# Rotary halves kept apart: query and key columns reordered at the weight cast, rotation by two products on VectorE

## The chip, the cores and the metric

The kernel runs on one core of one Trainium2 chip. The metric is the device time of one execution in microseconds (us), the median of several runs. Times and counts below come from the runs and from one execution taken by the hardware profiler.

## What is computed

One inference step through two decoder layers for a prompt of 1024 tokens and eight samples of one token each, 1032 columns in all. The model is 1024 wide, heads are 64 wide. Layer 0 mixes three dilated attentions of eight heads; layer 1 attends with sixteen query heads to a key and value of two heads. Each layer ends in a feed-forward block of width 2816 with a short convolution. The part that the change touches is how queries and keys come to be: projection, a norm per head, and rotary embedding.

```python
def rms_norm(x, g):
    xf = x.astype(jnp.float32)
    y = xf * lax.rsqrt(jnp.mean(xf * xf, axis=-1, keepdims=True) + EPS)
    return (y * g.astype(jnp.float32)).astype(x.dtype)

def rope(x, pos):
    ...
    x1, x2 = xf[..., :half], xf[..., half:]
    return jnp.concatenate([x1 * cos - x2 * sin, x2 * cos + x1 * sin], axis=-1).astype(x.dtype)

    qkv = (hn @ w_in).reshape(n, T, 3, N_GROUPS, A_HEADS, HEAD_DIM)
    for g, (window, dil) in enumerate(A_GROUPS):
        q = rope(rms_norm(qkv[:, :, 0, g], q_g[g]), pos)
        k = rope(rms_norm(qkv[:, :, 1, g], k_g[g]), pos)
        v = qkv[:, :, 2, g]
```

## The kernel before

**Layout.** Activations lie with features on the 128 partitions and the 1032 tokens along the free axis, cut into three thirds of 344 columns. A projection works chunk by chunk: a chunk is 128 output features, which are two heads of 64, one under the other. A weight unit holds the 1024 x 128 block of one chunk as 128 partitions x 1024.

**Products.** Float32 values are split into a high and a low part of a reduced type (fp32r). `product` (lines 370 to 372) multiplies one 128 x 128 block with a third in three matmuls: high x high, high x low, low x high. Eight blocks make a third, so a third of a chunk is 24 of these matmuls and a chunk 72.

**Weights.** Units go through a ring of three slots. SyncE loads a unit into `w_raw` (line 324), ScalarE casts it to `w_hi` (`split_hi`, line 335), GpSimd subtracts to get `w_lo` (`split_lo`, line 345). `split_hi` waits until the unit has landed and until TensorE is done with the slot. In layer 1 GpSimd scales the raw unit by the norm's gain first (line 354). The next load into a slot waits until the subtraction of the unit that lies in it is done.

**First projection** (layer 0): 36 chunks, of which 0 to 23 are queries and keys and 24 to 35 values. A small helper, `proj_a`, gives the order of every engine: chunk after chunk, third after third, with the follow-up work of the chunk before woven in. For a query or key third it is:

- TensorE: 24 matmuls of the next chunk (`proj_main`), then four small ones for this chunk (`proj_aux`, lines 855 and 856): the rotation matrix times the high and low part of the chunk into bank 1 of `aux`, and a matrix of ones per head times the high and low part of the squares into bank 0.
- ScalarE (`proj_evac`): waits for the third and for `chunk_out` of the same third of the chunk before; then the square (line 867), a copy times the gain (868), a cast of the square to its high part (870). `proj_stat`: Ln of the sums of squares (878), then Exp (880), which give the inverse root. Before the first third of chunk n it casts the weight unit n + 2.
- VectorE (`proj_split`): a cast of the chunk to its high part (886), its low part (888), and the low part of the squares (891). `proj_dve`: chunk times cosine (905), the rotated chunk out of PSUM times sine (907), their sum (910), and that times the inverse root into `outb` (913), which raises `chunk_out`. There are two buffers `outb`, and the first third waits until the store before the last has read its one.
- SyncE (`proj_a_sp`, from line 1000): in step n it issues the load of unit n + 3 and then the store of chunk n (`store_chunk`, line 998) to `scratch` in DRAM. So the load of unit n + 4 stands on its queue behind the store of chunk n.

```python
sp.wait_ge(chunk_out, 3 * c + 3)
sp.dma_start(to, outb[k]).then_inc(stored[k], 16)
```

A store moves 128 partitions x 1032 columns of float32, one row of `scratch` for each partition. Values are copied to `outb` and stored in the same way. After chunk 24 SyncE loads the sample columns of all queries and keys from `scratch` (`sample_cols_sp`, line 2626), once their stores are done; TensorE turns them into rows (`sample_rows_pe`, line 2671), which is in TensorE's order behind the third of chunk 25. Attention later reads `scratch`.

**Second projection** (layer 1): one key chunk, one value chunk, eight query chunks, with the same helpers (`proj_b_pe`, `proj_b_act`, `proj_b_dve`, `proj_b_sp`, lines 1023 to 1089). There SyncE issues the load of unit n + 4 ahead of the store of chunk n.

**Constants.** `gains_sp` (line 477) loads the per-head gains with eight small DMAs at the start, each gain row laid twice for the two heads. `head_ops` holds the ones and the rotation matrix, `rope` the cosines and sines.

Of the kernel before, what the change touches and what calls it, by code (L numbers as in the profile page):

```python
# [20 lines left out]
F32 = mybir.dt.float32  # L21
F32R = mybir.dt.float32r
# [42 lines left out]
C_ID, C_ONES, C_E64, C_E128, C_BLK, C_ROT = 0, 128, 256, 264, 272, 400  # L65
C_MASK = 528
# [6 lines left out]
def shape_constants():  # L73
# [24 lines left out]
    c[:, C_SIN:C_SIN + T] = np.sin(ang.astype(np.float64))  # L98
# [14 lines left out]
def build(nc, a, outs):  # L113
    with ExitStack() as ctx:
# [16 lines left out]
        head_ops = sb("head_ops", [P, 2, P], F32R)  # L131
# [22 lines left out]
        blk, rot = head_ops[:, 0, :], head_ops[:, 1, :]  # L154
# [42 lines left out]
        qg_split = sem("qg_split")  # L197
        aux_split = sem("aux_split")
        ssq_ready = sem("ssq_ready")
        rot_ready = sem("rot_ready")  # L200
        ln_done = sem("ln_done")
        r_ready = sem("r_ready")
        rot_used = sem("rot_used")
# [122 lines left out]

        def split_hi(act, u0, m=0, i=0):
# [6 lines left out]
            act.wait_ge(w_used, u - RING + 1)  # L334
            act.copy(w_hi[:, slot, :], w_raw[:, slot, :]).then_inc(hi_ready, 1)  # L335
# [169 lines left out]
        GAINS_IN = 16 * 9  # L505
        mask_stage, op_stage, head_rows, norm_rows = carve((NTILE + 1) * 1024, 7 * P, 2 * P, P, P)[1:]
# [81 lines left out]
        def conv_tables_pe(pe, n):  # L588

            l, part = divmod(n, 3)  # L590
            if n == 0:
                pe.wait_ge(conv_in, NORM_GAINS_IN + 16 * 2 * 4)
                pe.wait_ge(ln_done, 3 * Q_B)
                pe.wait_ge(rot_used, 3 * Q_B)
# [91 lines left out]
        def rows_in_dve(v):  # L686
# [18 lines left out]
            v.tensor_copy(head_ops[:].rearrange("p a n -> p (a n)"), op_stage).then_inc(const_set, 1)  # L705
# [108 lines left out]
        sq_hi, qg_hi, sq_lo, qg_lo = f_hi[:, 0, :], f_hi[:, 1, :], f_lo[:, 0, :], f_lo[:, 1, :]  # L814
# [2231 lines left out]
```

## Time and profile before

| | |
|---|---|
| Time, median of three runs | 2808.58 us (2805.2 to 2811.67) |
| Time of the profiled execution | 2808.22 us, with a span of 2806.0 us |
| Mean granted clock of TensorE in it | 0.964 |
| Stores of chunks | 46 of 516.0 KB |

The span is the time from the first to the last recorded instruction; what lies around it is 2.2 us. In the rows below an engine's busy time can overlap from one instruction to the next: matmuls are pipelined, so two that follow each other start closer together than either lasts. PE is TensorE, PEld its weight loads, DVE is VectorE, ACT ScalarE, POOL GpSimd, SPq the queue of SyncE. L913 is line 913 of the kernel. `arena` is one large buffer in which `outb`, the chunk, the squares and other scratch space lie, and `f_hi`, `f_lo` hold the split chunk and squares. The granted clock is a share of TensorE's full speed; 1.00 is the higher of its two levels, 2.4 GHz.

### The profile page before, as it was taken

The numbers are of one execution on the slowest core, as the hardware profiler recorded it, in microseconds if no ns is written. First come the engines' busy times: TensorE is split into PE (matmuls) and PEld (weight loads), VectorE is DVE, ScalarE is ACT, GpSimd is POOL, SyncE is SP. The second block draws the span as 40 slices with busy tenths as digits, with TensorE's granted clock in tenths as the row PEclk, the third lists the DMA queues.
The fourth block names the chain that finished last, engine by engine and source line by source line (L and its number), as shares of the span: only waits on it lengthen the run. The fifth ranks groups of instructions, "written<-read, shape, count | busy, mean of one in ns | idle before, by whom it ended". The sixth has DMA issues, their size and how long they took to land.

```text
span 2806.0 us, 45967 instructions
## 1 busy us (share of the span) xinstructions
PE 2672.6 (95%) x17542; PEld 2616.1 (93%) x17542; DVE 1771.0 (63%) x2794; ACT 986.6 (35%) x1868; POOL 731.4 (26%) x359
## 2 busy tenths in 40 slices
PE   7999999799989999999999979898999999999998
PEld 6999989799889999999999969798999999999998
DVE  6778836355636666666666768892356666666665
ACT  5666632466523111111111245782221111222112
POOL 2111112234332222222222243471222222222221
PEclk8999999887889999999999989898999999999999
DMA  3222257454333434444344112443633433334342
GB/s 117 84 82 75 78 154 237 143 159 146 101 89 79 90 88 92 88 86 88 87 87 88 49 38 86 156 158 104 124 88 86 86 86 86 86 86 86 86 87 72
DMA packets 226897, 279.90 MB, mean 100 GB/s; under 512 B 29922, under 2 KB 198250, under 8 KB 224706
## 3 DMA queue, kind: packets, MB, share of 16 engines
q1 hardware_dynamic: 226786, 278.41, 39.1%
q8 instruction: 71, 1.16, 0.2%
q14 instruction: 40, 0.33, 0.0%
HBM read 242.10 MB, written 125.67 MB: 131 GB/s over the span
## 4 chain that ended last, share of the span: by engine, by line
PE 83%; DVE 7%; issue 5%; ACT 3%; DMA 1%; POOL 1%; SPq 1%; DVEq 0%; ACTq 0%; POOLq 0%
PE acc L370 23%; PE acc L372 22%; PE acc L371 22%; PE aux L2008 2%; PE aux L2479 2%; PE acc L1975 2%; PE acc L1932 2%; PE aux L856 1%; PE aux L855 1%; PE acc L1966 1%; PE acc L2466 1%; DVE arena L1426 1%; PE acc L2449 1%; DVE arena L1445 1%; DVE f_lo L1447 1%
## 5 line engine op out<-in xcount | busy, mean ns | idle before, releaser
L370 PE MATMUL acc<-xh,w_hi 128*128 128x344 f32 x3504 | 1130.1, 323 | 19.1 <-DVE xl L756 7.1
L372 PE MATMUL acc<-xh,w_lo 128*128 128x344 f32 x3504 | 1122.8, 320 | 0.0
L371 PE MATMUL acc<-xl,w_hi 128*128 128x344 f32 x3504 | 1122.7, 320 | 0.0
L345 POOL TENSOR_TENSOR w_lo<-w_raw,w_hi 128x1024 fp32r<-128x1024 f32 x190 | 491.7, 2593 | 1726.1 <-ACT w_hi L335 1726.1
L370 PEld LDWEIGHTS acc<-xh,w_hi 128*128 128x128 f32 x3504 | 662.0, 189 | 24.5 <-issue 13.9
L371 PEld LDWEIGHTS acc<-xl,w_hi 128*128 128x128 f32 x3504 | 661.8, 189 | 0.2
L372 PEld LDWEIGHTS acc<-xh,w_lo 128*128 128x128 f32 x3504 | 661.8, 189 | 0.0
L1109 DVE TENSOR_TENSOR hT<-hT,acc 128x1032 f32<-128x1032 f32 x192 | 235.7, 1229 | 412.5 <-PE acc L372 412.5
L335 ACT CAST w_hi<-w_raw 128x1024 fp32r<-128x1024 f32 x190 | 197.5, 1050 | 562.0 <-PE acc L372 520.1
L370 PE MATMUL acc<-f_hi,w_hi 128*128 128x344 f32 x1056 | 340.6, 323 | 20.4 <-DVE f_lo L1447 15.5
L372 PE MATMUL acc<-f_hi,w_lo 128*128 128x344 f32 x1056 | 338.2, 320 | 0.0
L371 PE MATMUL acc<-f_lo,w_hi 128*128 128x344 f32 x1056 | 337.1, 319 | 0.0
L1426 DVE TENSOR_TENSOR arena<-arena,rinv 128x1032 f32<-128x1032 f32 x86 | 144.1, 1675 | 165.6 <-ACT arena L1338 150.9
L1338 ACT COPY arena<-acc 128x1032 f32<-128x1032 f32 x84 | 85.8, 1022 | 428.0 <-PE acc L372 428.0
L1428 DVE TENSOR_SCALAR arena<-arena,cw 128x1032 f32<-128x1032 f32 x86 | 225.8, 2626 | 15.8 <-DVE arena L1426 15.6
L370 PEld LDWEIGHTS acc<-f_hi,w_hi 128*128 128x128 f32 x1056 | 198.3, 188 | 28.2 <-issue 21.1
L372 PEld LDWEIGHTS acc<-f_hi,w_lo 128*128 128x128 f32 x1056 | 198.3, 188 | 0.0
L371 PEld LDWEIGHTS acc<-f_lo,w_hi 128*128 128x128 f32 x1056 | 198.1, 188 | 0.0
L1346 ACT CAST f_hi<-arena 128x1032 fp32r<-128x1032 f32 x42 | 44.3, 1055 | 279.0 <-DVE arena L1445 279.0
L1431 DVE SCALAR_TENSOR_TENSOR arena<-arena,cw 128x1024 f32<-128x1024 f32 x86 | 110.5, 1285 | 4.9
L1435 DVE SCALAR_TENSOR_TENSOR arena<-arena,cw 128x1024 f32<-128x1024 f32 x86 | 110.4, 1284 | 0.2
L2263 ACT ACTIVATE arena<-arena 128x128 f32<-128x128 f32 (+1 forms) x192 | 84.5, 443 | 46.0 <-DVE arena L2100 46.0
(326 smaller groups left out, 3155.3 us busy)
## 6 DMA issues: line engine op xcount, KB each, us to landing
out_a_w_sample<-in_cache_a_kv_w SPq DMA_DIRECT2D x23, 2848.0 KB
w_raw<-in_ffn_w_up SPq DMA_DIRECT2D x88, 512.0 KB, 3.8
scratch<-arena SPq DMA_DIRECT2D x46, 516.0 KB, 3.2
w_raw<-in_ffn_w_down SPq DMA_DIRECT2D x44, 512.0 KB, 3.5
w_raw<-in_a_w_in SPq DMA_DIRECT2D x36, 512.0 KB, 4.3
out_a_w_sample<-in_cache_a_kv_w SPq DMA_DIRECT2D x8, 2044.0 KB
w_hi<-scratch SPq DMA_DIRECT2D x17, 512.0 KB, 4.1
w_lo<-scratch SPq DMA_DIRECT2D x16, 512.0 KB, 5.9
```

Source lines behind the costliest of these rows:

```text
L335: act.copy(w_hi[:, slot, :], w_raw[:, slot, :]).then_inc(hi_ready, 1)
L345: pool.tensor_tensor(w_lo[:, slot, :], w_raw[:, slot, :], w_hi[:, slot, :].bitcast(F32), ALU.subtract).then_inc(lo_ready, 1)
L370: pe.matmul(out, whi, ahi, start=first, stop=False)
L371: pe.matmul(out, whi, alo, start=False, stop=False)
L372: return pe.matmul(out, wlo, ahi, start=False, stop=last)
L1109: v.tensor_tensor(thirds(hT[:, n, :]), thirds(hT[:, n, :]), acc_set(k), ALU.add).then_inc(h_added, 1)
L1338: act.copy(thirds(u_ext[which][:, 2:U1]), acc_set(k)).then_inc(up_evac, 1)
L1426: v.tensor_tensor(u[:, 2:U1], u[:, 2:U1], rinv[:], ALU.mult).then_inc(u_scaled, 1)
L1428: v.tensor_scalar(c[:, 0:T], u[:, 2:U1], w[2], w[3], ALU.mult, ALU.add).then_inc(conv_step, 1)
L1431: v.scalar_tensor_tensor(c[:, 0:SEQ], u[:, 1:SEQ + 1], w[1], c[:, 0:SEQ], ALU.mult, ALU.add) \
L1435: v.scalar_tensor_tensor(c[:, 0:SEQ], u[:, 0:SEQ], w[0], c[:, 0:SEQ], ALU.mult, ALU.add) \
L2263: act.activation(y, y, ACT.Exp, bias=stat_col(i, g, 0, h, t), scale=-1.0, accum_out=stat_col(i, g, 1, h, t)).then_inc(DA.exped, 1)
```

## The change

- **Order of columns.** A query or key chunk now has on its 128 partitions the first halves of both heads (2 x 32) and then the second halves of both heads (2 x 32). This is made where the weight unit is split: the cast on ScalarE and the subtraction on GpSimd become two instructions each, of 128 x 512, that read runs of 32 columns and write them in the new order. The value units keep one of 128 x 1024.
- **Rotation.** The rotated chunk is the other half of the partitions. Two products on VectorE, of 64 partitions each, read the other 64 partitions of the chunk and of the sines (whose sign now differs by half) and write to these 64. The rotation matrix, its matmuls, the bank of `aux`, the split of the chunk into high and low parts and its semaphores go. The matrix of ones follows the new order.
- **Store.** `scratch` keeps its layout, so a query or key chunk is put back into order by the store: two DMAs of 64 partitions, the first halves and the second halves, each with a DRAM side of two blocks (the heads) of 32 rows. Value chunks are stored in two DMAs too, of 64 plain rows each. Every count of `stored` doubles.
- **Gains.** Sixteen small DMAs where there were eight, by halves.
- **GpSimd's loop** over units 2 to 30 of the first projection is cut in two at unit 24.

```diff
@@ -76,10 +77,7 @@
     c[:, C_ONES:C_ONES + P] = 1.0
-    c[:, C_BLK:C_BLK + P] = i[:, None] // HD == i[None, :] // HD
-    for m in range(P):
-        half = m % HD < HD // 2
-        c[m + HD // 2 if half else m - HD // 2, C_ROT + m] = -1.0 if half else 1.0
+    c[:, C_BLK:C_BLK + P] = i[:, None] // QUART % 2 == i[None, :] // QUART % 2
     c[:, C_E64:C_E64 + NS] = i[:, None] % NS == np.arange(NS)
@@ -95,7 +93,7 @@
     c[:, C_COS:C_COS + T] = np.cos(ang.astype(np.float64))
-    c[:, C_SIN:C_SIN + T] = np.sin(ang.astype(np.float64))
+    c[:, C_SIN:C_SIN + T] = np.where(i[:, None] < HD, 1.0, -1.0) * np.sin(ang.astype(np.float64))
     return c
@@ -324,6 +318,19 @@
+        def by_halves(u0):
+
+            return U_QKV <= u0 < U_QKV + 24 or u0 == U_KV or U_BQ <= u0 < U_BOUT
+
+        def half_cols(w, f, turned):
+
+            if turned:
+                return w.rearrange("p (k f x) -> p f k x", k=KC, f=2)[:, f]
+            return w.rearrange("p (k h f d) -> p f k h d", k=KC, h=2, f=2)[:, f]
+
+        def as_heads(w):
+            return w.rearrange("p k (h d) -> p k h d", h=2)
+
         def split_hi(act, u0, m=0, i=0):
@@ -332,6 +339,11 @@
             act.wait_ge(w_used, u - RING + 1)
+            if by_halves(u0):
+                act.copy(as_heads(half_cols(w_hi[:, slot, :], 0, True)), half_cols(w_raw[:, slot, :], 0, False))
+                act.copy(as_heads(half_cols(w_hi[:, slot, :], 1, True)), half_cols(w_raw[:, slot, :], 1, False)) \
+                    .then_inc(hi_ready, 1)
+                return
             act.copy(w_hi[:, slot, :], w_raw[:, slot, :]).then_inc(hi_ready, 1)
@@ -342,6 +354,13 @@
             pool.wait_ge(hi_ready, u + 1)
+            if by_halves(u0):
+                for f in range(2):
+                    ins = pool.tensor_tensor(as_heads(half_cols(w_lo[:, slot, :], f, True)),
+                                             half_cols(w_raw[:, slot, :], f, False),
+                                             as_heads(half_cols(w_hi[:, slot, :].bitcast(F32), f, True)), ALU.subtract)
+                ins.then_inc(lo_ready, 1)
+                return
             pool.tensor_tensor(w_lo[:, slot, :], w_raw[:, slot, :], w_hi[:, slot, :].bitcast(F32),
@@ -480,8 +499,10 @@
                     [(36, 1, a["b_k_norm_g"]), (38, 8, a["b_q_norm_g"][0])]:
-                sp.dma_start(head_rows[c0:c0 + n, :].rearrange("c (h d) -> c h d", h=2),
-                             g.unsqueeze(0).unsqueeze(0).to_broadcast([n, 2, HD])).then_inc(tab_in, 16)
+                rows = head_rows[c0:c0 + n, :].rearrange("c (f h d) -> c f h d", f=2, h=2)
+                halves = g.rearrange("(f d) -> f d", f=2)
+                for f in range(2):
+                    sp.dma_start(rows[:, f], halves[f:f + 1].unsqueeze(0).to_broadcast([n, 2, QUART])).then_inc(tab_in, 16)
             sp.dma_start(neg_sink[:], a["b_sinks"][0].unsqueeze(0).to_broadcast([P, 2 * B_CHUNKS])).then_inc(const_in, 16)
@@ -847,14 +867,11 @@
-            for bank, m, hi, lo, n, used, ready in (
-                    (1, rot, qg_hi, qg_lo, 1, rot_used, rot_ready),
-                    (0, blk, sq_hi, sq_lo, 2, ln_done, ssq_ready)):
-                pe.wait_ge(aux_split, 2 * (3 * q + t) + n)
-                pe.wait_ge(used, 3 * q + t)
-                pe.matmul(aux[:, bank, 0:TH], m, third(hi, t), start=True, stop=False)
-                pe.matmul(aux[:, bank, 0:TH], m, third(lo, t), start=False, stop=True) \
-                    .then_inc(ready, 1)
+            n = 3 * q + t
+            pe.wait_ge(sq_lo_ready, n + 1)
+            pe.wait_ge(ln_done, n)
+            pe.matmul(aux[:, 0, 0:TH], blk[:], third(sq_hi, t), start=True, stop=False)
+            pe.matmul(aux[:, 0, 0:TH], blk[:], third(sq_lo, t), start=False, stop=True).then_inc(ssq_ready, 1)
@@ -883,19 +900,15 @@
             v.wait_ge(acc_evac, 3 * c + t + 1)
-            v.tensor_copy(third(qg_hi, t), third(qg, t)).then_inc(qg_split, 1)
-            v.wait_ge(qg_split, n + 1)
-            v.tensor_tensor(third(qg_lo, t), third(qg, t), third(qg_hi, t).bitcast(F32), ALU.subtract) \
-                .then_inc(aux_split, 1)
             v.wait_ge(sq_split, n + 1)
             v.tensor_tensor(third(sq_lo, t), third(sq_p, t), third(sq_hi, t).bitcast(F32), ALU.subtract) \
-                .then_inc(aux_split, 1)
+                .then_inc(sq_lo_ready, 1)
...
             if t == 0:
-                v.wait_ge(stored[k], 8 * (c - k) - 16)
+                v.wait_ge(stored[k], 16 * (c - k) - 32)
             if q is None:
@@ -903,12 +916,13 @@
             v.tensor_tensor(s1, third(qg, t), third(rope[:, 0, :], t), ALU.mult).then_inc(qk_step, 1)
-            v.wait_ge(rot_ready, 3 * q + t + 1)
-            v.tensor_tensor(s2, aux[:, 1, 0:TH], third(rope[:, 1, :], t), ALU.mult).then_inc(rot_used, 1)
-            v.wait_ge(qk_step, 2 * n + 1)
-            v.wait_ge(rot_used, 3 * q + t + 1)
+            for f in range(2):
+                other = slice(HD - HD * f, P - HD * f)
+                ins = v.tensor_tensor(s2[HD * f:HD * f + HD], third(qg, t)[other], third(rope[:, 1, :], t)[other], ALU.mult)
+            ins.then_inc(qk_step, 1)
+            v.wait_ge(qk_step, 3 * n + 2)
             v.tensor_tensor(s1, s1, s2, ALU.add).then_inc(qk_step, 1)
-            v.wait_ge(qk_step, 2 * n + 2)
+            v.wait_ge(qk_step, 3 * n + 3)
             v.wait_ge(r_ready, 3 * q + t + 1)
@@ -993,15 +1007,17 @@
-        def store_chunk(sp, c, k, to):
+        def store_chunk(sp, c, k, to, turned):
             sp.wait_ge(chunk_out, 3 * c + 3)
-            sp.dma_start(to, outb[k]).then_inc(stored[k], 16)
+            rows = to.rearrange("(h f d) t -> f h d t", h=2, f=2) if turned else to.rearrange("(f x) t -> f x t", f=2)
+            for f in range(2):
+                sp.dma_start(rows[f], outb[k][HD * f:HD * f + HD, :]).then_inc(stored[k], 16)
...
                     load(sp, wcols(w_in, e + 3 + BODY * i), U_QKV + 3 + e, BODY, i)
-                    store_chunk(sp, CH + e + BODY * i, e % 2, scratch[e + BODY * i])
+                    store_chunk(sp, CH + e + BODY * i, e % 2, scratch[e + BODY * i], True)
             for n in range(24, A_CHUNKS):
@@ -1084,7 +1100,7 @@
                     first_queries_sp(sp)
-                store_chunk(sp, CH_B + n, n % 2, scratch[A_CHUNKS + n])
+                store_chunk(sp, CH_B + n, n % 2, scratch[A_CHUNKS + n], n != 1)
                 if n == 6:
@@ -2950,7 +2965,8 @@
             rows_in_pool(pool)
-            units_pool(pool, U_QKV + 2, U_QKV + FIRST_SPLIT + 2)
+            units_pool(pool, U_QKV + 2, U_QKV + 24)
+            units_pool(pool, U_QKV + 24, U_QKV + FIRST_SPLIT + 2)
             split_a_lo(pool, 0, "k")
```

## Rows read from the trace of the kernel before

**Rows 1.** The page: busy time of each engine, share of the span, instructions.

```profile
PE 2672.6 (95%) x17542; PEld 2616.1 (93%) x17542; DVE 1771.0 (63%) x2794; ACT 986.6 (35%) x1868; POOL 731.4 (26%) x359
```

**Rows 2.** Three stretches: busy time of each engine, granted clock, DMA share, GB/s.

```profile
140.00:190.00 50.00, 50.00 (x319) 50.00 (x319) 39.70 (x79) 30.96 (x61) 9.97 (x4) 1.00 0.25 74
1646.00:1700.00 54.00, 48.01 (x301) 47.20 (x301) 37.07 (x55) 25.53 (x49) 24.19 (x12) 1.00 0.19 59
1700.00:1750.00 50.00, 50.00 (x319) 50.00 (x318) 45.00 (x84) 31.11 (x63) 13.25 (x7) 1.00 0.26 79
```

**Rows 3.** Timeline of TensorE: start in us, duration, line, operation, out<-in.

```profile
196.87 0.31 PE L855 MATMUL aux<-f_hi,head_ops 128*128 128x344 f32 x1
...
197.50 0.32 PE L370 MATMUL acc<-xh,w_hi 128*128 128x344 f32 x1
```

**Rows 4.** Timeline of the other engines over one chunk; in brackets idle time before.

```profile
190.04 0.52 DVE L913 TENSOR_TENSOR arena<-arena 128x344 f32<-128x344 f32 x1 [0.35 <-ACT arena L880]
...
190.73 0.34 SPq L998 DMA_DIRECT2D scratch<-arena  x1
...
191.32 0.40 SPq L324 DMA_DIRECT2D w_raw<-in_a_w_in  x1
...
195.57 1.06 ACT L335 CAST w_hi<-w_raw 128x1024 fp32r<-128x1024 f32 x1 [1.21 <-DMA w_raw<-in_a_w_in]
...
196.53 0.45 ACT L867 ACTIVATE arena<-acc 128x344 f32<-128x344 f32 x1
...
196.71 2.42 POOL L345 TENSOR_TENSOR w_lo<-w_raw,w_hi 128x1024 fp32r<-128x1024 f32 x1 [10.82 <-ACT w_hi L335]
...
197.38 0.52 DVE L907 TENSOR_TENSOR arena<-aux,rope 128x344 f32<-128x344 f32 x1 [0.74 <-PE aux L856]
...
197.84 0.54 ACT L878 ACTIVATE arena<-aux,eps 128x344 f32<-128x344 f32 x1
...
198.00 1.50 DVE L910 TENSOR_TENSOR arena<-arena 128x344 f32<-128x344 f32 x1
...
199.53 0.52 DVE L913 TENSOR_TENSOR arena<-arena 128x344 f32<-128x344 f32 x1
...
200.08 0.46 ACT L867 ACTIVATE arena<-acc 128x344 f32<-128x344 f32 x1 [1.17 <-DVE arena L913]
...
202.10 0.55 ACT L878 ACTIVATE arena<-aux,eps 128x344 f32<-128x344 f32 x1 [0.60 <-PE aux L856]
...
203.28 0.52 DVE L913 TENSOR_TENSOR arena<-arena 128x344 f32<-128x344 f32 x1 [0.36 <-ACT arena L880]
```

**Rows 5.** DMA issues of the whole span: count, KB each, median us to landing.

```profile
w_raw<-in_ffn_w_up SPq DMA_DIRECT2D x88, 512.0 KB, 3.8
scratch<-arena SPq DMA_DIRECT2D x46, 516.0 KB, 3.2
...
cst<-in_consts SPq DMA_DIRECT2D x1, 136.0 KB, 2.2
```

**Rows 6.** Groups by form: busy us, mean ns of one, idle us before, releaser.

```profile
L2332 POOL TENSOR_TENSOR arena<-arena,rinv 128x512 f32<-128x512 f32 x8 | 10.0, 1270 | 5.6 <-DVE rinv L2192 5.6
...
L2250 POOL TENSOR_TENSOR xl<-w_lo,xh 128x512 fp32r<-128x512 f32 x8 | 11.8, 1497 | 13.2 <-ACT xh L2242 13.2
...
L2275 ACT CAST xh<-arena 128x512 fp32r<-128x512 f32 x8 | 4.6, 614 | 14.6 <-POOL arena L2332 14.6
...
L2242 ACT CAST xh<-w_lo 128x512 fp32r<-128x512 f32 x8 | 8.6, 1129 | 0.0
```

**Rows 7.** Timeline of SyncE's queue; last, a wait: us, how often, longest.

```profile
376.08 0.34 SPq L998 DMA_DIRECT2D scratch<-arena  x1
...
379.30 0.39 SPq L2626 DMA_DIRECT2D u_tail<-scratch  x1
...
PE aux L2671 <- DMA u_tail<-scratch: 6.7, 1, 6.7
```

**Rows 8.** Timeline of GpSimd and VectorE in the second projection.

```profile
1712.98 2.17 POOL L354 TENSOR_TENSOR w_raw<-w_raw,norm_g 128x1024 f32<-128x1024 f32 x1
...
1713.32 2.03 DVE L886 CAST f_hi<-arena 128x344 fp32r<-128x344 f32 x1
```

More of the change, by code:

```diff
@@ L62 @@
 U_END = U_FFN1 + FFN_UNITS
-C_ID, C_ONES, C_E64, C_E128, C_BLK, C_ROT = 0, 128, 256, 264, 272, 400
-C_MASK = 528
+C_ID, C_ONES, C_E64, C_E128, C_BLK = 0, 128, 256, 264, 272
+C_MASK = 400
+QUART = HD // 2
 C_COS, C_SIN = C_MASK + 7 * P, C_MASK + 7 * P + T
@@ L130, in build @@
         cst = sb("cst", [P, C_BLK])
-        head_ops = sb("head_ops", [P, 2, P], F32R)
+        blk = sb("blk", [P, P], F32R)
         rope = sb("rope", [P, 2, T])
@@ L153, in build @@
         ones = cst[:, C_ONES:C_ONES + P]
-        blk, rot = head_ops[:, 0, :], head_ops[:, 1, :]
         def carve(*sizes):
@@ L196, in build @@
         sq_split = sem("sq_split")
-        qg_split = sem("qg_split")
-        aux_split = sem("aux_split")
+        sq_lo_ready = sem("sq_lo_ready")
         ssq_ready = sem("ssq_ready")
-        rot_ready = sem("rot_ready")
         ln_done = sem("ln_done")
         r_ready = sem("r_ready")
-        rot_used = sem("rot_used")
         qk_step = sem("qk_step")
@@ L504, in build @@
         CONSTS_IN = 16 * 3
-        GAINS_IN = 16 * 9
-        mask_stage, op_stage, head_rows, norm_rows = carve((NTILE + 1) * 1024, 7 * P, 2 * P, P, P)[1:]
+        GAINS_IN = 16 * 17
+        mask_stage, op_stage, head_rows, norm_rows = carve((NTILE + 1) * 1024, 7 * P, P, P, P)[1:]
         head_rows, norm_rows = head_rows[0:46], norm_rows[0:5 * KC]
@@ L593, in conv_tables_pe @@
                 pe.wait_ge(ln_done, 3 * Q_B)
-                pe.wait_ge(rot_used, 3 * Q_B)
                 pe.wait_ge(ZA.kt, 2 * NG)
@@ L704, in rows_in_dve @@
             v.tensor_copy(head_g[:], row_bank(("heads", 0, 0))[:, 0:46]).then_inc(gains_set, 1)
-            v.tensor_copy(head_ops[:].rearrange("p a n -> p (a n)"), op_stage).then_inc(const_set, 1)
+            v.tensor_copy(blk[:], op_stage).then_inc(const_set, 1)
             v.wait_ge(n_stat, 17)
@@ L813, in build @@
         outb = [ob0, ob1]
-        sq_hi, qg_hi, sq_lo, qg_lo = f_hi[:, 0, :], f_hi[:, 1, :], f_lo[:, 0, :], f_lo[:, 1, :]
+        sq_hi, sq_lo = f_hi[:, 0, :], f_lo[:, 0, :]
         def third(x, t):
@@ L1017, in proj_a_sp @@
                     sample_keys_sp(sp, 2 * (n - CONV_AT))
-                store_chunk(sp, CH + n, n % 2, scratch[n])
+                store_chunk(sp, CH + n, n % 2, scratch[n], False)
                 if n == 24:
@@ L1812, in first_loads_sp @@
             sp.wait_ge(chunk_out, 3 * (CH + 24))
-            sp.wait_ge(stored[0], 16 * 12)
-            sp.wait_ge(stored[1], 16 * 12)
+            sp.wait_ge(stored[0], 32 * 12)
+            sp.wait_ge(stored[1], 32 * 12)
             sp.dma_start(raw_a(0, "k"), rows_in_scratch(1, 0)).then_inc(DA.k_in[2], 16)
@@ L1818, in first_values_sp @@
         def first_values_sp(sp):
-            sp.wait_ge(stored[0], 16 * 13)
+            sp.wait_ge(stored[0], 32 * 13)
             sp.dma_start(raw_a(0, "v"), rows_in_scratch(2, 0)).then_inc(DA.v_in[0], 16)
@@ L1890, in attn_a_sp @@
                     for n in range(2):
-                        sp.wait_ge(stored[n], 16 * A_CHUNKS // 2)
+                        sp.wait_ge(stored[n], 32 * A_CHUNKS // 2)
                     sp.dma_start(s_vcols, scratch[24:A_CHUNKS, :, SEQ:T].rearrange("c p t -> p c t")).then_inc(ZA.cols, 16)
@@ L2134, in probs_a @@
                 for n in range(2):
-                    eng.wait_ge(stored[n], 16 * A_CHUNKS // 2)
+                    eng.wait_ge(stored[n], 32 * A_CHUNKS // 2)
             if u >= 2:
@@ L2360, in wait_stored_b @@
         def wait_stored_b(eng, n):
-            eng.wait_ge(stored[n % 2], 16 * ((A_CHUNKS + n) // 2 + 1))
+            eng.wait_ge(stored[n % 2], 32 * ((A_CHUNKS + n) // 2 + 1))
         def keys_b_sp(sp, kv, to):
@@ L2526, in attn_b_dve @@
                 if k in (0, 3):
-                    v_.wait_ge(stored[k % 2], 16 * 46 // 2)
+                    v_.wait_ge(stored[k % 2], 32 * 46 // 2)
                 if k < UNITS_B:
@@ L2624, in sample_cols_sp @@
             for n in range(2):
-                sp.wait_ge(stored[n], 16 * 12)
+                sp.wait_ge(stored[n], 32 * 12)
             sp.dma_start(s_cols, scratch[0:24, :, SEQ:T].rearrange("c p t -> p c t")).then_inc(ZA.cols, 16)
@@ L2666, in sample_rows_pe @@
                 pe.wait_ge(ln_done, 3 * Q_B)
-                pe.wait_ge(rot_used, 3 * Q_B)
             if n >= 2:
@@ L2920, in _ @@
             for k in range(2):
-                sp.wait_ge(stored[k], 16 * A_CHUNKS // 2)
+                sp.wait_ge(stored[k], 32 * A_CHUNKS // 2)
             attn_a_sp(sp)
```

## The prediction

> **What bounds the kernel now.** I read the page first: TensorE is busy 95% of the span [rows 1]. I then cut the span into stretches [rows 2]. In the projection of queries and keys, 140 to 190 us, TensorE is busy 50.00 of 50 us at a granted clock of 1.00, VectorE 39.70, ScalarE 30.96. In the second layer's projection it is full from 1700 to 1750, and loses 6 us of the 54 before that. So in both places TensorE sets the time, and a product taken off it looks like time gained.
>
> The next view is the order of time on TensorE [rows 3]: the four small products of a third (rotation twice, sum of squares twice) start at 196.87 and the next main product at 197.50, so one costs 0.63 / 4 = 0.157 us. A chunk of 84 products takes 13.24 us, line 913 to line 913 (190.04 to 203.28) [rows 4].
>
> The last view is the order of time on the other engines over one chunk [rows 4], and the reader is to see a ring in it. The last multiplication of a chunk (line 913, start 190.04) lets SyncE issue the store (190.73) and, behind it on the same queue, the load of a later weight unit (191.32). ScalarE has come to the cast of that unit and waits 1.21 us for the load (195.57). Only behind the cast comes the square of the next chunk (196.53), then in order the Ln of the second third (197.84), line 913 of that third (199.53), the next square (200.08), the Ln of the last third (202.10) and line 913 again (203.28), which releases the next store. The legs without waits are 0.69 + 0.59 + 4.25 + 0.96, then 1.31 (square to Ln) + 1.18 (Ln to 913), 0.55, and 1.31 + 1.18 again: 12.02 us. The chunk has 13.24. Of the 1.22 between, 0.51 is line 913 at 199.53 and not at 197.84 + 1.18, behind a line 910 that took 1.50 us while GpSimd ran; 0.71 is the last Ln, at 202.10 and not at 200.08 + 1.31, which waited for TensorE. So **TensorE is ahead of a second bound by 0.7 us a chunk**, and that bound holds a store and a load.
>
> **The change part by part.** *TensorE:* 24 + 9 chunks lose two products in each of 3 thirds, 198 in all, 198 x 0.157 = 31.1 us, of which 22.6 us are in the first projection (0.94 a chunk, leaving 78 products = 12.3 us) and 8.5 us in the second.
>
> *VectorE:* a third loses the cast of line 886, the subtraction of 888 and the product out of PSUM of line 907, and gains two products of 64 partitions from SBUF. These have as many columns as line 907, 0.52 us [rows 4], and I price each at that; the bounds are half of it and twice it. Seven instructions become six, on an engine that is 79% busy [rows 2]: no cost on the path. But GpSimd's subtraction (196.71 to 199.13) let line 907 through in 0.52 us and held line 910 until 199.50 [rows 4], and the new products read SBUF alone, as 910 does. In the ring this strikes only line 913 of the second third, by 0.2 us a chunk (0 to 0.6).
>
> *ScalarE and GpSimd:* the cast of 1.06 us becomes two of 512 columns. A dense one takes 0.614, a strided one 1.129 [rows 6]; runs of 32 columns are nearest to dense, so +0.1 us a chunk (bound +1.2). GpSimd's 2.42 becomes two of 1.27 (bound 1.5) [rows 6]; it is off the path, and delays only what is counted above.
>
> *The gains* take eight more small DMAs at the start. TensorE asks for them only behind the first third of chunk 0; cost 0, and 3 us (eight issues of about 0.4) if that cover is gone. The halved constants and dropped semaphores cost nothing.
>
> *The store.* It becomes two DMAs, both ahead of the load on SyncE's queue. The second issue costs 0.34 to 0.59 us, the spacing of rows 4, but the load waits in line behind the store's bytes anyway, so about 0.1. What matters is how the bytes travel. Of a query or key chunk each half now has 64 partitions on the SBUF side, and on the DRAM side two blocks (the heads) of 32 rows. Before, both sides count 128 rows. If a transfer is dealt out to the DMA engines along the outermost count of its sides, such a half has two shares, hence two engines instead of sixteen, and both halves the same two. No row of before shows a large transfer with so small an outer count, so I bound it. By landings, 136 KB take 2.2 us and 516 KB 3.2 [rows 5]: 380 KB per us over sixteen engines, 24.3 GB/s each; a chunk's 516 KB then take 1.36 us on sixteen and 10.9 on two, 9.5 more. By the queue: a load without a store ahead lands in 3.8 [rows 5], behind one it takes 0.59 + 4.25 from the store's issue, so the store holds it by 1.04; eight times that is 8.3, 7.3 more. By the share, 74 GB/s at 0.25 of sixteen engines [rows 2] is 18.5 GB/s each: 1.8 and 14.3, 12.5 more. I take **8.4 us**, between the two lower, since the share counts stores and loads that disturb each other; the ends 7.3 and 12.5 stay for the range, and nil if sixteen engines still share it. The load's part on those two engines stands in line behind all of this, and the cast waits for the whole load.
>
> The Trainium skill speaks against the change here (DMA: Bandwidth & Descriptors, Why a DMA increments its semaphore by 16 and not by 1): a DMA is dealt to the largest number of engines up to 16 that divides the outermost counts of both sides. By that rule these halves ride on two engines, those of the values (64 rows on both sides) on sixteen; no row of this case shows it.
>
> *First projection:* the ring becomes 12.0 + 0.1 + 0.2 + 8.4 = 20.7 us, far over TensorE's 12.3. Over the 23 steps from chunk 0 to chunk 23 that is 23 x (20.7 - 13.24) = +172 us.
>
> *Its end:* TensorE waits 6.7 us for the sample columns, whose load (379.30) waits for the last key chunk's store (376.08) [rows 7]: +8.4. The stores of the value chunks stay ahead of nothing but attention's first loads: +0.4.
>
> *Second projection:* the program issues a load one store earlier there, so it has a chunk more to hide in: 10.9 us of store in 13.2 us of chunk. GpSimd works more in it: line 354 of 2.17 us behind the subtraction, which held the cast of line 886 for 2.03 us [rows 8]. I take 0, between the 8.5 us of products saved and +10 us.
>
> The sum is 172 + 8.4 + 0.4 = +180 us on the profiled execution's own 2808.2 us: **2989 us**. The median of the runs, 2808.58, is 0.4 us higher, which is nothing here. About 0.2%, 5.6 us, is what a measurement can tell from no change.
>
> **The rivals.** *The half-stores still use sixteen engines (0.11).* For it: the bytes are the same, and nothing in the rows ties a store to two engines. Then the ring is 12.0 + 0.1 + 0.1 + 0.2 = 12.4, just above TensorE's 12.3, and the first projection gives 23 x 0.84 = 19 us; the second gives about 8; the two ends cost 0.8. That is 2808.2 - 26 = 2782, or 2771 if both stretches are TensorE's alone and the 6 us lost at the second one's start go too. It decides from the point where the store's bytes hold the load for less than 0.9 us more than now, the distance from 12.3 to 13.24: about ten engines.
>
> *Half the engines or half their rate (0.05).* If 64 partitions reach only half the ways into SBUF, a store takes 1.4 us more (1.36 doubled), the ring is 13.8, and 23 x 0.5 = 12 us are lost in the first stretch and about 8 won in the second: 2812, too near to call. The Trainium skill (SBUF — State Buffer, Door 1: The DMA port swizzle) says that 64 partitions reach 8 of 16 ports; by it alone the time would be this one.
>
> *Two engines, but dear casts.* If runs of 32 columns cost ScalarE what a stride costs, the ring gets 1.1 us more, +25 us: 3014. It lies inside the forecast's own range and has no chance of its own.
>
> **How the numbers follow.** Two engines have 0.84: the outermost counts of the two sides have nothing larger than 2 in common, and the sixteenfold sharing of before goes with equal counts of 128. The rivals have 0.11 and 0.05. The forecast's range: with 7.3 us and the second stretch's whole saving, 23 x 6.4 + 7.3 - 8.5 = +146, 2954; with 12.5 us, 23 x 11.6 + 12.5 = +279, 3087. That holds 8 times in 10, so the range is not stretched to the rivals. Slower takes 0.84 and 0.02 of the middle rival, faster 0.11 and 0.01 of it, the same 0.02.
>
> **What would show it.** Right: the cast (new line in split_hi) waits some 9 us for the DMA in each chunk, the load lands in about 13 us and not 4.3, chunks follow at 20 to 22 us, TensorE falls to 60% in the first projection and its clock may drop there. The value chunks keep their pace. Wrong: chunks at 12.3 to 12.5 us with TensorE full, which means that the halves went over all engines; or the wait is there but at ScalarE's casts or VectorE's products, which would be a right sign for a wrong reason.

## The result, and the profile after

The changed kernel takes 3085.69 us, the median of four runs (3080.33 to 3088.27), against 2808.2 for the kernel before on the same chip: a ratio of 1.0987, with a 95% interval of 1.0973 to 1.1. It is slower by 277 us. The forecast was 2989 us in a range of 2954 to 3087: right in sign and in the mechanism of the first projection, 97 us too low in size, and inside the range by 1.3 us. The profiled execution took 3085.14 us, with a span of 3083.4, 277.4 more than before.

The page of the changed kernel: busy time of each engine [rows 1], and from its DMA issues the stores and the loads of the first projection (count, KB each, median us to landing); the last line is the load's of the kernel before.

```profile
PE 2703.5 (88%) x17344; PEld 2640.3 (86%) x17344; DVE 1727.0 (56%) x2695; ACT 986.4 (32%) x1901; POOL 734.9 (24%) x392
...
scratch<-arena SPq DMA_DIRECT2D x92, 258.0 KB
w_raw<-in_a_w_in SPq DMA_DIRECT2D x36, 512.0 KB, 15.0
```

```profile
w_raw<-in_a_w_in SPq DMA_DIRECT2D x36, 512.0 KB, 4.3
```

TensorE has 198 matmuls fewer, and VectorE 44 us less work. TensorE's busy time is 31 us longer all the same: its mean granted clock is 0.926, where it was 0.964, so some of its work runs more slowly. But what matters is that a load of the first projection now lands 15.0 us after its issue (median). Before, it was 4.3.

Seven stretches of the changed kernel, in the form of [rows 2]; the first two cover the chunks 0 to 12 or so, the next four lie inside the chunk after the store issued at 285.56 us, the last inside an earlier chunk.

```profile
60.00:200.00 140.00, 89.81 (x512) 88.31 (x512) 57.58 (x114) 49.20 (x104) 15.40 (x12) 0.80 0.14 44
200.00:372.00 172.00, 106.42 (x551) 104.22 (x549) 61.61 (x126) 56.56 (x119) 17.41 (x14) 0.79 0.14 44
288.00:289.00 1.00, 1.00 (x8) 1.00 (x7) 0.00 (x0) 0.43 (x1) 0.00 (x0) 1.00 0.09 29
290.00:291.00 1.00, 1.00 (x8) 1.00 (x7) 1.00 (x3) 0.00 (x0) 0.00 (x0) 1.00 1.08 323
292.00:298.00 6.00, 4.41 (x28) 4.12 (x27) 0.71 (x2) 0.00 (x0) 0.00 (x0) 1.00 0.13 52
301.00:302.00 1.00, 0.00 (x0) 0.00 (x0) 0.00 (x0) 0.00 (x0) 0.00 (x0) 0.50 0.07 20
231.00:237.00 6.00, 3.70 (x13) 3.73 (x14) 3.10 (x7) 4.93 (x11) 2.49 (x2) 0.50 0.00 0
```

TensorE, full before, is busy 64% and 62%. The fifth row is the heart of the case: from 292 to 298 us the DMA engines are busy at a share of 0.13, which is two of sixteen (0.125), and move 52 GB/s. All sixteen are busy at 290 to 291, when most of the load passes. After that two engines go on with the rest of the store and with what they have of the load, until 302; only then can the cast start. The last row shows TensorE's clock at its lower level after the gap in its work. In the ring this costs nothing: the legs behind the cast are as long as before, as the next rows show.

One chunk of the changed kernel in order of time, to be laid beside [rows 4]; line 927 is what line 913 was, 1014 the store, 318 the load, 343 and 344 the two casts, 884 the square, 895 the Ln.

```profile
212.84 0.52 DVE L927 TENSOR_TENSOR arena<-arena 128x344 f32<-128x344 f32 x1
...
213.53 1.31 SPq L1014 DMA_DIRECT2D scratch<-arena  x2
...
215.09 1.46 SPq L318 DMA_DIRECT2D w_raw<-in_a_w_in  x1
...
230.26 0.62 ACT L343 CAST w_hi<-w_raw 128x512 fp32r<-128x512 f32 x1 [12.49 <-DMA w_raw<-in_a_w_in]
230.79 0.61 ACT L344 CAST w_hi<-w_raw 128x512 fp32r<-128x512 f32 x1
231.31 0.45 ACT L884 ACTIVATE arena<-acc 128x344 f32<-128x344 f32 x1
...
232.61 0.54 ACT L895 ACTIVATE arena<-aux,eps 128x344 f32<-128x344 f32 x1
...
233.78 0.56 DVE L927 TENSOR_TENSOR arena<-arena 128x344 f32<-128x344 f32 x1 [12.91 <-ACT arena L897]
234.37 0.46 ACT L884 ACTIVATE arena<-acc 128x344 f32<-128x344 f32 x1 [0.69 <-DVE arena L927]
235.69 0.54 ACT L895 ACTIVATE arena<-aux,eps 128x344 f32<-128x344 f32 x1
236.85 0.52 DVE L927 TENSOR_TENSOR arena<-arena 128x344 f32<-128x344 f32 x1
```

From line 927 to line 927 it is 24.01 us, and the legs are those of the ring of before: 0.69 to the store, 1.56 to the load (0.59 before), 15.17 to the cast (4.25), 1.05 to the square (0.96), then 1.30, 1.17, 0.59, 1.32 and 1.16 (5.53 in all before without the waits, 5.54 now). The ring has closed and nothing else stands in it: 0.97 us more from the store's first issue to the load's issue, 10.92 more from there to the cast, 0.09 more for the second cast.

Where the 277 us lie, by the start of a chunk's first store issue in the two timelines of SyncE's queue (us of each span):

```
store of chunk      before    after    stretch grows by
0                    71.57    69.60     -2.0
23 (last key)       376.08   621.70    247.6   (23 chunks: 13.24 -> 24.00 each)
25                  395.45   652.83     11.8
34                  502.47   759.84      0.0
0 of second proj.  1669.42  1923.67     -3.1
8 of second proj.  1773.43  2041.90     14.2
end of the span    2806.0   3083.4       8.9
```

The waits of the changed kernel at the end of the first projection and in the second (us in total, times, longest): TensorE's wait for the sample columns was 6.7 us [rows 7]; GpSimd's waits for a load of the second projection were 4.3 us (2 times); VectorE's waits for a store to free `outb` are new.

```profile
PE aux L2686 <- DMA u_tail<-scratch: 18.5, 1, 18.5
...
POOL w_raw L373 <- DMA w_raw<-in_b_w_q: 41.2, 4, 12.8
...
DVE arena L918 <- DMA scratch<-arena: 18.6, 4, 9.8
```

### The profile page after: what moved, and what is told of

Same layout as the page of the kernel before. It is cut to its first block, busy times and chain, and to the rows that moved or that the text cites. A ratio compares the mean times of both kernels' runs of the same rounds, so it can differ in the third digit from the quotient of the medians.

```text
span 3083.4 us, 45468 instructions
## 1 busy us (share of the span) xinstructions
PE 2703.5 (88%) x17344; PEld 2640.3 (86%) x17344; DVE 1727.0 (56%) x2695; ACT 986.4 (32%) x1901; POOL 734.9 (24%) x392
## 4 chain that ended last, share of the span: by engine, by line
PE 62%; DMA 15%; DVE 9%; issue 6%; ACT 5%; SPq 2%; POOL 1%; DVEq 0%; ACTq 0%; POOLq 0%
PE acc L389 17%; PE acc L391 17%; PE acc L390 16%; DMA w_raw<-in_a_w_in 11%; PE aux L2024 2%; PE aux L2495 2%; DMA w_raw<-in_b_w_q 2%; SPq L1014 1%; PE acc L1991 1%; PE acc L1948 1%; PE acc L1982 1%; DVE arena L927 1%; PE acc L2482 1%; DVE arena L921 1%; DVE arena L1442 1%
## 5 line engine op out<-in xcount | busy, mean ns | idle before, releaser
L389 PE MATMUL acc<-xh,w_hi 128*128 128x344 f32 x3504 | 1153.0, 329 | 19.8 <-DVE xl L776 7.5
L390 PE MATMUL acc<-xl,w_hi 128*128 128x344 f32 x3504 | 1144.3, 327 | 0.0
L391 PE MATMUL acc<-xh,w_lo 128*128 128x344 f32 x3504 | 1142.9, 326 | 0.0
L364 POOL TENSOR_TENSOR w_lo<-w_raw,w_hi 128x1024 fp32r<-128x1024 f32 x157 | 410.6, 2621 | 1455.4 <-ACT w_hi L347 1455.4
L389 PEld LDWEIGHTS acc<-xh,w_hi 128*128 128x128 f32 x3504 | 682.3, 195 | 25.4 <-issue 13.7
L347 ACT CAST w_hi<-w_raw 128x1024 fp32r<-128x1024 f32 x157 | 162.9, 1050 | 584.2 <-PE acc L391 521.1
L927 DVE TENSOR_TENSOR arena<-arena 128x344 f32<-128x344 f32 x99 | 58.9, 595 | 361.5 <-ACT arena L897 358.4
L873 PE MATMUL aux<-f_hi,blk 128*128 128x344 f32 x99 | 40.3, 407 | 238.8 <-ACT arena L895 235.9
L873 PEld LDWEIGHTS aux<-f_hi,blk 128*128 128x128 f32 x99 | 21.1, 214 | 247.4 <-issue 243.9
L359 POOL TENSOR_TENSOR w_lo<-w_raw,w_hi 128x512 fp32r<-128x512 f32 x66 | 85.7, 1321 | 505.3 <-ACT w_hi L344 505.3
```

What stands on the lines that cost most here:

```text
L359: ins = pool.tensor_tensor(as_heads(half_cols(w_lo[:, slot, :], f, True)), half_cols(w_raw[:, slot, :], f, False), as_heads(half_cols(w_hi ...
L389: pe.matmul(out, whi, ahi, start=first, stop=False)
L390: pe.matmul(out, whi, alo, start=False, stop=False)
L391: return pe.matmul(out, wlo, ahi, start=False, stop=last)
L927: v.tensor_tensor(third(outb[k], t), s1, third(rr, t), ALU.mult).then_inc(chunk_out, 1)
```

## The experiments

My theory was that the outer count of 2 on the DRAM side deals each half-store to two DMA engines, and that the load behind it, the cast behind that and the squares behind the cast make a ring of it. The rivals: the 64 partitions or the doubled issue are what costs; or the casts and the products of 64 partitions are; or two engines would bind wherever the load stands.

**Outer counts of 4, 8 and 16.** The changed kernel, with the DRAM side of each half-store cut into more and smaller blocks (g = 4, 8 and 16). These three kernels and the one of the next experiment put the rows of queries and keys into another order than attention reads, and serve for their times alone.

```diff
-rows = to.rearrange("(h f d) t -> f h d t", h=2, f=2) if turned ...
+rows = to.rearrange("(g x d) t -> x g d t", g=4, x=2) if turned ...
```

> The changed kernel, with the same two half-stores of 64 partitions for a query or key chunk, but the DRAM side of each counts 4 blocks of 16 rows and not 2 of 32 (the rows of queries and keys land in scratch in another order; nothing else changes). My theory, that a half-store is dealt to as many DMA engines as its smaller outer count: the changed kernel shows a store's bytes at 43 GB/s on two engines, 516 KB in 12.3 us; on four they take 6.1, so a chunk goes from 24.0 to 17.9 us, the first projection gains 23 x 6.1 = 141 us, its end some 7, the second projection some 20: about 2917 us. Rival, that what costs is the 64 partitions or the second DMA of a store: no change, 3085. Rival, that the casts or the products of 64 partitions cost the time: no change, 3085.

> As the run with 4 blocks, with 8 blocks of 8 rows on the DRAM side of each half-store (rows of queries and keys land in another order). Theory of dealing by the outer count: eight engines, 3.1 us for a chunk's bytes, a chunk at 14.8 us, 23 x 9.2 = 212 us gained in the first projection, 9 at its end, 23 in the second: about 2841 us. Both rivals: 3085.

> As the run with 4 blocks, with 16 blocks of 4 rows on the DRAM side of each half-store (rows of queries and keys land in another order). Theory: sixteen engines as in the kernel before; left over are the second issue (0.97 us a chunk in the changed kernel) and the two casts: a chunk at 13.2 us where TensorE alone needs 12.3, so about 2803 us, near the kernel before. If a store through 64 partitions is half as fast, 1.4 us a chunk more: 2835. If the outer count does nothing: 3085.

The load's row among the DMA issues, for 4, 8 and 16 blocks:

```profile
w_raw<-in_a_w_in SPq DMA_DIRECT2D x36, 512.0 KB, 10.3
```

```profile
w_raw<-in_a_w_in SPq DMA_DIRECT2D x36, 512.0 KB, 6.3
```

```profile
w_raw<-in_a_w_in SPq DMA_DIRECT2D x36, 512.0 KB, 4.5
```

The DMA share when most of the load has passed, with 4 blocks and with 8:

```profile
269.00:270.00 1.00, 1.00 (x9) 1.00 (x8) 0.58 (x2) 0.00 (x0) 0.00 (x0) 1.00 0.25 103
```

```profile
262.00:263.00 1.00, 1.00 (x8) 1.00 (x7) 0.00 (x0) 0.00 (x0) 0.00 (x0) 1.00 0.51 153
```

```
outer count    2 (the change)     4        8        16
median us      3085.69         2951.34  2855.68  2804.74
us a chunk     24.00           19.25    15.48    13.48
```

(a chunk: the stores of chunks 0 and 23 start at 69.61 and 512.43 with 4 blocks, 70.46 and 426.50 with 8, 70.06 and 380.19 with 16; the difference over 23). With 16 blocks the kernel is back beside the one before, ratio 0.9988 (0.9978 to 0.9998), with the same two issues, the same 64 partitions, the same casts and products. The shares, 0.13, 0.25 and 0.51, are those of two, four and eight engines of sixteen. So the outer count is the cause of the loss, and the 64 partitions are not; half-stores have a smaller price, which shows further down. The forecasts for 4 and 8 were 34 and 15 us too low: four engines took 4.75 us off a chunk and not 6.1. It is no even halving since the ends of the transfer do not shrink with it: with 4 blocks the engines move 103 and 96 GB/s from 269 to 271 us, but 41 and 45 in the two before the load's bytes (264 to 266) and 71, 45 and 34 in the last three (271 to 274). Why the ends are slow is open.

**The store alone.** The kernel before, with nothing of the change but its store (and the counts of `stored` that go with it):

```diff
-sp.dma_start(to, outb[k]).then_inc(stored[k], 16)
+rows = to.rearrange("(h f d) t -> f h d t", h=2, f=2)
+for f in range(2):
+    sp.dma_start(rows[f], outb[k][HD * f:HD * f + HD, :]).then_inc(stored[k], 16)
```

> The kernel before, with nothing but the store of the change: two DMAs of 64 partitions, the DRAM side of each two blocks of 32 rows (all chunks land in scratch in another order). Theory: the store alone makes the loss: the ring of 12.0 us gets 0.97 for the second issue and 10.9 for the bytes on two engines, 23.9 a chunk against 13.24, 23 x 10.7 = 245 us, 12 at the end of the first projection, 10 to 20 in the second, nothing won on TensorE: about 3080 us. The value chunks are stored in the same way here, up to 40 more if they come to bound. Rival, that casts and products of 64 partitions carry the loss: 2808 to 2815.

Measured: 3146.28 us. Two stores that follow each other, on SyncE's queue:

```profile
240.29 1.28 SPq L1000 DMA_DIRECT2D scratch<-arena  x2
...
264.40 1.29 SPq L1000 DMA_DIRECT2D scratch<-arena  x2
```

24.11 us a chunk, as in the changed kernel, with the old casts, the old products and the rotation matmuls in place. So the rest of the change costs next to nothing in the ring. It is slower than the changed kernel, and than the forecast of about 3080 with up to 40 more, because here the value chunks are stored by twos as well: from the store of chunk 24 to that of chunk 34 it is 183.1 us (627.75 to 810.88), 125.4 before (377.09 to 502.47), 57.7 more.

**The load ahead of the store.** The changed kernel, with the loads of the first projection issued one unit earlier, as the second has it:

```diff
+load(sp, wcols(w_in, 3), U_QKV + 3)
 with sp.Fori(0, 24 // BODY) as i:
     for e in range(BODY):
-        load(sp, wcols(w_in, e + 3 + BODY * i), U_QKV + 3 + e, BODY, i)
+        load(sp, wcols(w_in, e + 4 + BODY * i), U_QKV + 4 + e, BODY, i)
...
```

> The changed kernel with its stores on two engines, but in the first projection the load of unit n + 4 is issued ahead of the store of chunk n, as in the second. Theory of the ring (the cast waits for a load that stands behind the store): the ring opens, and what is left is what two engines can carry of store and load, some 15.2 us a chunk as in the second projection of the changed kernel; 23 x (24.0 - 15.2) = 202 us gained, about 2883 us. Rival, that two engines bind by themselves wherever the load stands: no change, 3085. If nothing of the store were left in the way, 12.3 a chunk: about 2805.

Measured: 2839.17 us, ratio 1.0108 (1.0089 to 1.0126), better than forecast. The store still goes on two engines; a stretch of it:

```profile
276.00:283.00 7.00, 5.64 (x35) 5.30 (x35) 6.76 (x12) 3.47 (x9) 1.76 (x2) 1.00 0.13 50
```

The stores of chunks 0 and 23 start at 71.15 and 375.21, so a chunk takes 13.22 us. The ring is open: 10.8 us a chunk came from its order alone, on the same two engines. What is left is about what two engines can carry: between two loads, from 275 to 286 us, the share is 0.13 throughout, at 46 GB/s in the mean. The store's 516 KB and an eighth of the load's 512 KB, the part of two engines if sixteen share it evenly, are 12.9 us at that rate, an estimate. VectorE waits 38.2 us for stores here (18 times) and TensorE still 20.4 for the sample columns.

**Both mended.** Each half-store cut by heads into two DMAs of 32 plain rows, and the load ahead:

```diff
-    sp.dma_start(rows[f], outb[k][HD * f:HD * f + HD, :]).then_inc(stored[k], 16)
+    for h in range(2):
+        r0 = HD * f + QUART * h
+        sp.dma_start(rows[f, h], outb[k][r0:r0 + QUART, :]).then_inc(stored[k], 16)
...
```

> The changed kernel with each half-store cut by heads into two DMAs of 32 plain rows (four DMAs a chunk, outer counts 32 on both sides, so sixteen engines by the theory), and the load ahead of the store. Theory: neither the bytes nor the four issues are in the ring any more, TensorE sets the pace with 78 products, 12.3 us a chunk, where the run with 16 blocks had 13.48: 2805 - 23 x 1.2 = 2777 us, 31 below the kernel before. Rival, that ScalarE's or VectorE's chain becomes the bound: 12.5 to 13.2 us a chunk, 2782 to 2798. Rival, that 64 or 32 partitions slow the store: nothing to be seen of it here, since the load no longer waits.

Measured: **2778.69 us**, ratio 0.9892 (0.9877 to 0.9907): 1.1% under the kernel before, and faster than both kernels. The stretch of [rows 2]:

```profile
140.00:190.00 50.00, 50.00 (x320) 50.00 (x319) 43.75 (x76) 33.59 (x70) 12.10 (x8) 1.00 0.31 84
```

TensorE is full again, now with 78 products a chunk, 12.26 us each (stores at 69.81 and 351.86). It is 31 us under the kernel before (2809.64 on the same chip), the 31.1 that the prediction gave to the products taken off TensorE.

**Which of the two mends is needed?** The four DMAs with the load behind them:

> The changed kernel with each half-store cut by heads into two DMAs of 32 plain rows, and the load still behind the store. Theory: sixteen engines, so no bytes to wait for beyond those of the kernel before, but four issues stand ahead of the load. Two of them put the load 1.66 us behind the first in the run with 16 blocks, so four put it some 2.9 behind: 13.48 + 1.3 = 14.8 us a chunk, 2805 + 23 x 1.3 = about 2835 us. If issues are hidden behind the transfers: 2805. If it is two engines again for another reason: 3085.

Measured: 2804.85 us, ratio 0.9988 (0.9978 to 0.9997). One chunk of it on SyncE's queue and at the cast:

```profile
259.67 1.80 SPq L1016 DMA_DIRECT2D scratch<-arena  x4
...
261.72 0.41 SPq L318 DMA_DIRECT2D w_raw<-in_a_w_in  x1
...
265.51 0.62 ACT L343 CAST w_hi<-w_raw 128x512 fp32r<-128x512 f32 x1 [3.54 <-DMA w_raw<-in_a_w_in]
```

My price for the issues was wrong. Four put the load 2.05 us behind the first, not 2.9, and the load then needs 3.79 us to the cast, where 4.43 were needed behind two; together 5.84 against 6.09, and a chunk of 13.49 us (stores at 70.06 and 380.29). The store's first bytes travel while the later ones are issued: the issues last until 261.47 us, and from 260.5 to 261.5 the sixteen engines are busy already (share 1.01, 223 GB/s). And the load ahead alone, in the kernel before:

> The kernel before with the load ahead of the store and nothing else. Theory: TensorE has 84 products a chunk there and is busy the whole time, and the ring lies 0.7 us under it, so taking the store out of the ring wins nothing: 13.24 us a chunk, 2804 to 2811 us. Rival, that the load's place is worth something by itself: below 2800.

Measured: 2808.71 us, ratio 1.0002 (0.9993 to 1.0012): nothing, as TensorE is full there. So the early load pays only once TensorE has less to do, and the spread of the store only gets back to even.

**Half-stores in the kernel before**, each of 64 plain rows (`rows = to.rearrange("(f x) t -> f x t", f=2)`):

> The kernel before, with nothing but its store cut into two DMAs of 64 plain rows, counts 64 on both sides. Theory: sixteen engines; only the second issue is added, 0.97 us a chunk, which fills the 0.7 us that TensorE was ahead of the ring: a chunk at 13.24 to 13.5, 2808 to 2815 us. Rival, that a store through 64 partitions is half as fast: 1.4 us more, 14.4 a chunk, 2835.

Measured: 2821.14 us, ratio 1.0045 (1.0029 to 1.006). One chunk:

```profile
250.52 1.14 SPq L1000 DMA_DIRECT2D scratch<-arena  x2
...
251.91 0.39 SPq L324 DMA_DIRECT2D w_raw<-in_a_w_in  x1
...
256.81 1.05 ACT L335 CAST w_hi<-w_raw 128x1024 fp32r<-128x1024 f32 x1 [4.00 <-DMA w_raw<-in_a_w_in]
```

The load is 0.80 us later behind the first issue (1.39 against 0.59) and 0.65 slower behind the bytes (4.90 against 4.25); a chunk is 13.72 us (stores at 71.02 and 386.60), between the forecast's two cases, 13.24 to 13.5 and 14.4. The first microsecond of a store's bytes, in the kernel before and with half-stores, shows what the halves do:

```profile
191.50:192.50 1.00, 1.00 (x8) 1.00 (x8) 0.72 (x2) 0.53 (x2) 0.00 (x0) 1.00 0.97 338
```

```profile
251.50:252.50 1.00, 1.00 (x9) 1.00 (x8) 0.92 (x3) 0.97 (x3) 0.00 (x0) 1.00 0.95 194
```

All sixteen engines are busy in both, but with half-stores they move 194 GB/s and not 338 (in another chunk of each 198 and 392). So the halves do travel more slowly. How the 1.45 us from the first issue to the cast (6.29 against 4.84) divide between this and the second issue is open.

**Another order of columns.** Feature by feature, the two heads side by side. The halves of a head still lie 64 partitions apart, a store is one DMA of 128 partitions, and its DRAM side counts 64 features first:

```diff
+act.copy(by_heads(w_hi[:, slot, :], True), by_heads(w_raw[:, slot, :], False)).then_inc(hi_ready, 1)
...
+sp.dma_start(to.rearrange("(h e) t -> e h t", h=2) if turned else to, outb[k]).then_inc(stored[k], 16)
...
```

> The load ahead of the store, and another order of columns in its place: feature by feature, the two heads side by side (partition 2e + h), so that the two halves still lie 64 partitions apart and a store is one DMA of 128 partitions whose DRAM side counts 64 features, then 2 heads. Cast and subtraction are one instruction each of 1024 columns, read in runs of 64 and written at every second column. Theory: sixteen engines, one issue, a chunk at TensorE's 12.3 us: 2777 us. Rival, that the strided cast and subtraction are dear: one strided cast of 1024 takes 2.05 us in the kernel before and not 1.06, on an engine that is 62% busy, so 12.3 to 12.9 us a chunk, 2777 to 2790.

> The order of columns with the heads side by side (one store DMA of 128 partitions), with the load behind the store as in the kernel before. Theory: the ring is that of the kernel before, 12.0 us, with 0.1 for the cast, and TensorE needs 12.26: a chunk at 12.3 to 12.7 us, 1 to 10 us above the run with the load ahead, 2794 to 2803 us. Some 16 us of that is the gains' loading at the start, in runs of one element, which has nothing to do with the ring. Rival, that a DRAM side of 64 features of 2 heads is slower than 128 plain rows: over 13 us a chunk, 2810 or more.

Measured: 2793.08 us with the load ahead, ratio 0.9944 (0.993 to 0.9958), and 2800.05 without, 0.9973 (0.9963 to 0.9983). A chunk takes 12.26 us with the load ahead (stores at 85.01 and 367.04) and 12.56 without (85.71 and 374.57). Of the kernel with the load ahead, the cast's group and the start's longest wait of TensorE:

```profile
L338 ACT CAST w_hi<-w_raw 128x1024 fp32r<-128x1024 f32 x33 | 37.4, 1134 | 5.2 <-POOL w_raw L363 5.2
```

```profile
PE acc L552 <- DMA arena<-in_b_q_norm_g: 18.4, 1, 18.4
```

Written at every second column, the cast takes 1134 ns, against 1050 dense, so that rival falls. What keeps this kernel 14 us behind the best, and above its forecast of 2777 to 2790, is its start: the gains come in runs of one element, TensorE waits 18.4 us for them, and the first store starts at 85.01 and not at 69.81. Without the early load the ring closes at 12.56 us: in the chunk from 261.25 it is 5.25 us from the store's issue to the cast, 4.84 before, and the ring of before had 12.02. So with one undivided store even the load's old place does little harm.

## Why the prediction came out as it did

**What bounds the kernel.** Right. The ring read out of [rows 4], 0.7 us under TensorE, is the one that closed, leg by leg. The signs that were named came, each somewhat larger than said: the cast waits 12.49 us for the load, chunks follow at 24.00 us, TensorE is at 62% to 64%, and the value chunks keep their pace (0.0 in the table).

**TensorE's saving.** Right in size: 84 to 78 products took the chunk from 13.24 to 12.26, 0.98 where 0.94 was said, as soon as nothing else held it. In the second projection the run with 16 blocks shows the same: from its store 0 to its store 8 it takes 95.2 us, 104.0 before, where 8.5 us of products were said.

**VectorE.** The products of 64 partitions take 0.525 us in the first projection of the changed kernel, 0.52 was taken. That GpSimd would hold them was not seen there (its subtraction falls into a gap of VectorE's); with both mends it was: 848 ns in the mean, and off the path.

**Casts.** 0.62 and 0.61 us, 0.09 on the path where 0.1 was taken. **Gains.** No cost: the first store starts 2 us earlier than before.

**The store's bytes and the second issue.** The mechanism was right, the term mis-sized. From the store's first issue to the cast it is 16.73 us where it was 4.84: 11.89 more, where 8.4 for the bytes and 0.1 for the second issue were said. By the legs 10.92 of it lie behind the load's issue, inside 7.3 to 12.5, and 0.97 ahead of it; but the legs do not tell the two causes apart, since a load issued earlier might only have stood in line longer, as the prediction argued. The steady rate had been estimated well: 24.3 GB/s an engine by the landings, 26 measured, which makes 10.2 us for 516 KB. Two things were left out. One is the load's own part on the same two engines, which the prediction named and gave no time: an eighth of 512 KB is 1.3 us at 52 GB/s, an estimate. The other is the two ends of the transfer, where the engines move less, 29 GB/s at 288 us and 20 at 301. The Trainium skill's rule (DMA: Bandwidth & Descriptors, Why a DMA increments its semaphore by 16 and not by 1), that a DMA takes the largest number of engines up to 16 that divides both outermost counts, agrees with the shares of 0.13, 0.25 and 0.51 and with the four runs of 2, 4, 8 and 16 blocks.

**The sum.** Two terms of 0.1 were priced, one for the casts and one for the second issue, and the first rival's ring has both; the forecast's own ring of 20.7 us has only one. That is a slip of 2.3 us over 23 chunks. It and the 3.4 us by which store and issue were too small on each chunk, less the 0.2 for GpSimd that did not come, are the 76 us by which the first projection grew more than forecast (247.6 against 172), out of 97 in all.

**The end of the first projection.** 8.4 said for the sample columns, 11.8 measured (18.5 less 6.7), the same term again; 0.4 said for the value chunks, 0.0 measured.

**Second projection.** 0 said, +14.2 in it and +8.9 behind it measured: 23 more. The step that failed is "10.9 us of store in 13.2 us of chunk": the load's part and the slow ends come on top of the store's 10.9, and the run with the load ahead, whose first projection has the same order, shows that store and load fill about 13.2 us between them, with nothing to spare. So `outb` came free late (18.6 us of waits) and GpSimd's load too (41.2). That the last stores then came late for attention, the 8.9 us behind, is likely and not shown. The stretch between the two projections was 3.1 us shorter; I did not find out why.

**The rivals.** Sixteen engines is what the run with 16 blocks shows, 2804.74 us, 23 above the 2782 that this rival was given: there the cast starts 6.09 us after the store's first issue, 1.25 later than with one store. Half the rate was to cost 1.4 us a chunk. It was no rival but a smaller cost beside the main one: half-stores move 194 GB/s where the whole one moves 338, and with the second issue they cost 1.45 us from the first issue to the cast in the kernel before. The Trainium skill's rule (SBUF — State Buffer, Door 1: The DMA port swizzle), that 64 partitions reach 8 of 16 ports, agrees with this rate. Dear casts fell.

**Luck.** That 3085.69 us lies inside the range is luck. Its upper end, 3087, was reckoned with 12.5 us of bytes, 12.5 at the end of the first projection and nothing in the second. Measured were 10.92 and 11.8, and the 23 us lost in the second projection and behind it, for which that end held nothing, made up most of the difference.

## What to carry to other kernels

When a layout change moves a transpose into a store, look at the outermost count of both sides of the DMA, not only at its bytes: 2 where there were 128 put two engines to work and not sixteen, and the load behind a store of 516 KB reached its cast 16.73 us after the store's issue and not 4.84. Then ask what stands behind that store on its queue; if it is a load that the next step waits for, put the load ahead, and order the columns so that the outermost count stays a multiple of sixteen (16, 32 and 64 were tried here), if possible in one store of all 128 partitions. A second bound 0.7 us under the first one is not slack for anything that adds a wait.

## What the runs showed of the hardware that I had not expected

- A transfer on two engines moved 52 GB/s at its best, 26 an engine, more than the 18.5 to 24.3 that the rows of before gave where sixteen worked; between two loads it was 46 in the mean (275 to 286 us of the run with the load ahead).
- Sixteen busy engines moved 194 GB/s of a half-store of 64 partitions, and 338 of a store of 128.
- Four store DMAs of 32 rows ahead of a load delay it no more than two of 64 partitions: 5.84 us against 6.09 (with 16 blocks) from the first issue to the cast.
- A cast on ScalarE that writes every second fp32 column is 8% slower than a dense one (1134 against 1050 ns), while the one in [rows 6] of 1129 ns, which reads every eighth column and writes dense, is slower by 84%.
